# Gate and up products of three gated feed-forward blocks by Strassen's scheme: seven block products in place of eight

### What does this kernel compute?

```python
D_MODEL, SEQ, D_FF_2 = 1024, 512, 2816

def swiglu(h, wg, wu, wd):
    return (jax.nn.silu(h @ wg) * (h @ wu)) @ wd

for l in range(2):
    ...
    h = modulated_norm(x, norm_g[l, 0], sh1, sc1)
    x = x + 0.5 * g1 * swiglu(h, ffn_wg[l, 0], ffn_wu[l, 0], ffn_wd[l, 0])
    ...   # attention and pooling (l = 0), or a short convolution (l = 1)
    h = modulated_norm(x, norm_g[l, 2], sh3, sc3)
    x = x + 0.5 * g3 * swiglu(h, ffn_wg[l, 1], ffn_wu[l, 1], ffn_wd[l, 1])
```

### What does the change do?

In the last three feed-forward blocks a gate (or up) product of a unit, 1024 channels x 256 outputs by 512 tokens, is cut in two along each of its three axes. In place of eight block products (512 channels x 128 outputs by 256 tokens) seven are made, in the form with 15 additions: four sums of weight blocks for each unit (`block_sum`, DVE, 128x512 each), four sums of activation blocks once for each feed-forward block (`raw_sums`, `sums_lo`, `first_sum_lo`), and the sums of the results through PSUM accumulation, copies (`kept`, ACT) and additions (`first_block`, `fourth_block`, `second_block`, DVE) of 128x256. High and low parts are made of the sums, in seven batches of 128x1024 for a pair. The first two pairs of each of the three blocks stay as they were (`PLAIN_PAIRS`), so nine pairs in each block change. The diff is cut to its core.

```diff
+    SEVEN = [(0, 1), (1, 0), (1, 1)]
+    PLAIN_PAIRS = 2
+
+    def seven_from(l, j, g):
+        if (l, j) not in SEVEN:
+            return GROUPS[g] // 2
+        return PLAIN_PAIRS if g == 0 else 0
...
+        def raw_block(s, n, k):
+            return w_raw[:, s, :].rearrange("p (k n) -> p k n", n=PAN)[:, 4 * k:4 * k + 4, n * P:(n + 1) * P]
...
+        def first_bank(s):
+            return po[:, s, 0, 0:QT]
+
+        def third_bank(s):
+            return pm[:, 2 * s, 0:QT]
+
+        def other_bank(s):
+            return po[:, s, 1, 0:QT]
...
+            def block_product(o, batch, place, hi, lo, start=False):
+
+                wh, wl = ring_hi(batch), ring_lo(batch)
+                for k in range(4):
+                    if batch <= 3:
+                        c = slice(place * 4 * P + k * P, place * 4 * P + (k + 1) * P)
+                    else:
+                        c = slice(k * PAN + place * P, k * PAN + (place + 1) * P)
+                    pe.matmul(o, wh[:, c], hi[:, k, :], start=(start and k == 0), stop=False, skip_group_check=True)
+                    pe.matmul(o, wh[:, c], lo[:, k, :], start=False, stop=False, skip_group_check=True)
+                    mm = pe.matmul(o, wl[:, c], hi[:, k, :], start=False, stop=(k == 3), skip_group_check=True)
+                return mm
+
+            b11 = (a_hi[:, 0:4, H[0]], a_lo[:, 0:4, H[0]])
+            b21 = (a_hi[:, 4:8, H[0]], a_lo[:, 4:8, H[0]])
+            b22 = (a_hi[:, 4:8, H[1]], a_lo[:, 4:8, H[1]])
+            t1 = (a_hi[:, 0:4, H[1]], a_lo[:, 0:4, H[1]])
+            t2, t3, t4 = [(t_hi[:, m], t_lo[:, m]) for m in range(3)]
+
+            def seven_products(l, j, g, i):
+
+                ug = U_FFN[l, j, g] + 2 * i
+                w = SEVEN_FIRST[l, j, g] + i
+                e = SEVEN.index((l, j))
+                head = i == seven_from(l, j, g)
+                opening = head and g == 0
+
+                pe.wait_ge(s_x_dve, x_dve.after("lo1", w))
+                if head:
+                    pe.wait_ge(out_taken[0], ug + 2)
+                else:
+                    pe.wait_ge(s_y_act, y_act.after("silu21", w - 1))
+                block_product(first_bank(0), 1, 0, *b11, start=True).then_inc(s_y_pe, y_pe.one("p1g"))
+                block_product(third_bank(0), 1, 1, *b21, start=True).then_inc(s_y_pe, y_pe.one("p2g"))
+                pe.wait_ge(s_x_dve, x_dve.after("lo2", w))
+                if head:
+                    pe.wait_ge(out_taken[1], ug + 2)
+                else:
+                    pe.wait_ge(s_y_dve, y_dve.after("mul21", w - 1))
+                block_product(first_bank(1), 2, 0, *b11, start=True).then_inc(s_y_pe, y_pe.one("p1u"))
+                block_product(third_bank(1), 2, 1, *b21, start=True).then_inc(s_y_pe, y_pe.one("p2u"))
+
+                pe.wait_ge(s_x_dve, x_dve.after("lo3", w))
+                pe.wait_ge(s_y_dve, y_dve.after("c11g", w))
+                if opening:
+                    pe.wait_ge(s_t_dve, t_dve.after("lo2", e))
+                block_product(first_bank(0), 3, 0, *t2).then_inc(s_y_pe, y_pe.one("p6g"))
+                pe.wait_ge(s_x_dve, x_dve.after("lo4", w))
+                if not head:
+                    pe.wait_ge(s_y_dve, y_dve.after("c12g", w - 1))
+                if opening:
+                    pe.wait_ge(s_t_dve, t_dve.after("lo1", e))
+                block_product(other_bank(0), 4, 1, *t1, start=True)
+                pe.wait_ge(s_y_dve, y_dve.after("c11u", w))
+                block_product(first_bank(1), 3, 1, *t2).then_inc(s_y_pe, y_pe.one("p6u"))
+                pe.wait_ge(s_y_act, y_act.after("u2g", w))
+                if opening:
+                    pe.wait_ge(s_t_dve, t_dve.after("lo3", e))
+                block_product(first_bank(0), 4, 0, *t3).then_inc(s_y_pe, y_pe.one("p7g"))
+                pe.wait_ge(s_x_dve, x_dve.after("lo5", w))
+                if not head:
+                    pe.wait_ge(s_y_dve, y_dve.after("c12u", w - 1))
+                block_product(other_bank(1), 5, 1, *t1, start=True)
+                pe.wait_ge(s_y_act, y_act.after("u2u", w))
+                block_product(first_bank(1), 5, 0, *t3).then_inc(s_y_pe, y_pe.one("p7u"))
+                pe.wait_ge(lo_done, 2 * ug + 2)
+                pe.wait_ge(s_y_act, y_act.after("u3g", w))
+                if opening:
+                    pe.wait_ge(s_t_dve, t_dve.after("lo4", e))
+                block_product(first_bank(0), 6, 1, *t4).then_inc(s_y_pe, y_pe.one("p4g"))
+                pe.wait_ge(s_y_dve, y_dve.after("c22g", w))
+                block_product(other_bank(0), 6, 0, *b22).then_inc(chunk_done, 2)
+                pe.wait_ge(lo_done, 2 * ug + 4)
+                pe.wait_ge(s_y_act, y_act.after("u3u", w))
+                block_product(first_bank(1), 7, 1, *t4).then_inc(s_y_pe, y_pe.one("p4u"))
+                pe.wait_ge(s_y_dve, y_dve.after("c22u", w))
+                block_product(other_bank(1), 7, 0, *b22).then_inc(chunk_done, 2)
...
+                    if (l, j) in SEVEN:
+                        for i in range(1, seven_from(l, j, g)):
+                            product(0, i * 2 + u0, DK, a_hi, a_lo)
+                            product(1, i * 2 + u0 + 1, DK, a_hi, a_lo)
+                        for i in range(seven_from(l, j, g), n // 2):
+                            seven_products(l, j, g, i)
+                    else:
+                        with pe.Fori(0 if g else 1, n // 2) as i:
+                            product(0, i * 2 + u0, DK, a_hi, a_lo)
+                            product(1, i * 2 + u0 + 1, DK, a_hi, a_lo)
...
+            def seven_taken(l, j, g, i):
+
+                un = U_FFN[l, j, g] + 2 * i
+                w = SEVEN_FIRST[l, j, g] + i
+                head = i == seven_from(l, j, g)
+                more = i + 1 < GROUPS[g] // 2
+
+                def ahead(batch):
+                    if more:
+                        block_hi(batch, l, j, g, i + 1)
+
+                def kept(step, s, q, after):
+                    act.wait_ge(s_y_pe, y_pe.after(after, w))
+                    act.activation(ev[:, 1, q * QT:(q + 1) * QT], first_bank(s), ACT.Copy)\
+                        .then_inc(s_y_act, y_act.one(step))
+
+                if not head:
+                    act.wait_ge(s_y_dve, y_dve.after("c12g", w - 1))
+                kept("u1g", 0, 0, "p1g")
+                if not head:
+                    act.wait_ge(s_y_dve, y_dve.after("mul1", w - 1))
+                    hidden_hi(l, j, g, i - 1)
+                    act.wait_ge(s_y_dve, y_dve.after("c12u", w - 1))
+                elif g == 0:
+                    act.wait_ge(out_taken[1], un + 2)
+                    hidden_hi(l, j, g, i - 1)
+                kept("u1u", 1, 2, "p1u")
+                if head:
+                    for batch in range(5, 8):
+                        block_hi(batch, l, j, g, i)
+                ahead(1)
+                kept("u2g", 0, 0, "p6g")
+                ahead(2)
+                kept("u2u", 1, 2, "p6u")
+                kept("u3g", 0, 1, "p7g")
+                if not more:
+                    next_hi(un + 2, 0)
+                ahead(3)
+                kept("u3u", 1, 3, "p7u")
+                ahead(4)
+                act.wait_ge(s_y_pe, y_pe.after("p4g", w))
+                act.activation(ev[:, 0, 2 * QT:3 * QT], first_bank(0), ACT.Silu).then_inc(s_y_act, y_act.one("silu21"))
+                ahead(5)
+                ahead(6)
+                if not more:
+                    next_hi(un + 3, 1)
+                act.wait_ge(s_y_dve, y_dve.after("c22g", w))
+                act.activation(ev[:, 0, 3 * QT:4 * QT], ev[:, 0, 3 * QT:4 * QT], ACT.Silu)\
+                    .then_inc(s_y_act, y_act.one("silu22"))
+                ahead(7)
+                act.wait_ge(s_y_dve, y_dve.after("c12g", w))
+                act.activation(ev[:, 0, 0:2 * QT], ev[:, 0, 0:2 * QT], ACT.Silu).then_inc(s_y_act, y_act.one("silu1"))
+                if not more:
+                    act.wait_ge(s_y_dve, y_dve.after("mul1", w))
+                    hidden_hi(l, j, g, i)
...
+                    if ahead is not None and v >= 2:
+                        ahead(v)
+                    elif v < 2 or (more and (v == 2 or then is None)):
...
+            def block_sum(step, l, j, g, i):
+
+                w = SEVEN_FIRST[l, j, g] + i
+                c = step[-1]
+                s = "gu".index(c)
+                if step[:2] == "s3":
+                    dve.wait_ge(s_x_dve, x_dve.after("lo1" if c == "g" else "lo2", w))
+                    out_, a, b, op = raw_block(s, 0, 0), raw_block(s, 0, 0), raw_block(s, 1, 0), ALU.subtract
+                elif step[:2] == "s2":
+                    dve.wait_ge(s_x_dve, x_dve.after("s3" + c, w))
+                    out_, a, b, op = sum_block(s), raw_block(s, 1, 1), raw_block(s, 0, 0), ALU.subtract
+                elif step[:2] == "s4":
+                    dve.wait_ge(s_x_dve, x_dve.after("s2" + c, w))
```

(248 more changed lines are left out.)

83 lines of the change are left out of this document (79 added, 4 removed).

### What does the profiler show before the change?

One profiled execution on the slowest core, in us unless ns is written; L12 is line 12 of the kernel. 1 busy time (PEld: TensorE's weight loads), 2 busy tenths in 40 slices (PEclk: granted clock), 3 DMA queues, 4 the chain that ended last, 5 costly groups with the idle time before them and its releaser, 6 DMA issues.

```text
span 2705.9 us, 32623 instructions
## 1 busy us (share of the span) xinstructions
PE 2690.2 (99%) x13009; PEld 2258.7 (83%) x13009; DVE 1433.3 (53%) x1607; ACT 939.5 (35%) x1179; POOL 71.2 (3%) x119
## 2 busy tenths in 40 slices
PE   8999999999999999999999999999999999999999
PEld 7888988888888888888878888888888888888887
DVE  7677554686667675657565333363333454533333
ACT  5555532433223422224554222243222332432222
POOL 1000000000000000001300000000000000000000
PEclk9999999999999999999999999999999999999999
DMA  4111222565555465654122322233322222233222
GB/s 142 63 62 62 79 94 94 180 224 206 198 198 178 149 210 201 216 186 129 56 70 87 100 93 93 91 96 99 103 93 93 94 94 95 93 104 97 93 93 78
DMA packets 257887, 323.73 MB, mean 120 GB/s; under 512 B 5766, under 2 KB 248708, under 8 KB 249604
## 3 DMA queue, kind: packets, MB, share of 16 engines
q1 hardware_dynamic: 245904, 245.12, 28.5%
q0 software_dynamic: 9216, 75.50, 7.5%
q10 hardware_dynamic: 2676, 1.84, 0.2%
HBM read 320.34 MB, written 2.10 MB: 119 GB/s over the span
## 4 chain that ended last, share of the span: by engine, by line
PE 99%; ACT 0%; DVE 0%; DMA 0%; issue 0%; ACTq 0%; DVEq 0%
PE po L674 25%; PE po L675 25%; PE po L676 25%; PE po L844 2%; PE pm L874 2%; PE po L846 1%; PE po L845 1%; PE po L743 1%; PE po L745 1%; PE po L758 1%; PE po L777 1%; PE po L791 1%; PE po L786 1%; PE po L836 1%; PE po L837 1%; PE po L838 1%
## 5 line engine op out<-in xcount | busy, mean ns | idle before, releaser
L1964 DVE TENSOR_TENSOR w_lo<-w_raw,w_hi 128x1024 fp32r<-128x1024 f32 x472 | 562.0, 1221 | 447.1 <-ACT w_hi L1344 446.3
L1344 ACT ACTIVATE w_hi<-w_raw 128x1024 fp32r<-128x1024 f32 x470 | 476.7, 1051 | 883.4 <-PE po L676 862.6
L674 PE MATMUL po<-a_hi,w_hi 128*128 128x512 f32 x1840 | 716.2, 389 | 0.0
L676 PE MATMUL po<-a_hi,w_lo 128*128 128x512 f32 x1840 | 715.9, 389 | 0.0
L675 PE MATMUL po<-a_lo,w_hi 128*128 128x512 f32 x1840 | 715.8, 389 | 0.0
L674 PEld LDWEIGHTS po<-a_hi,w_hi 128*128 128x128 f32 x1840 | 345.4, 188 | 71.7
L675 PEld LDWEIGHTS po<-a_lo,w_hi 128*128 128x128 f32 x1840 | 345.4, 188 | 71.6
L676 PEld LDWEIGHTS po<-a_hi,w_lo 128*128 128x128 f32 x1840 | 345.4, 188 | 71.5
L674 PE MATMUL po<-b_hi,w_hi 128*128 128x512 f32 x1008 | 392.7, 390 | 0.0
L676 PE MATMUL po<-b_hi,w_lo 128*128 128x512 f32 x1008 | 392.2, 389 | 0.0
L675 PE MATMUL po<-b_lo,w_hi 128*128 128x512 f32 x1008 | 392.2, 389 | 0.0
(11 more groups left out here) (398 smaller groups left out, 2917.9 us busy)
## 6 DMA issues: line engine op xcount, KB each, us to landing
ada_in<-in_w_ada_dram POOLq DMA_DIRECT2D x64, 1152.0 KB, 5.5
w_raw<-in_ffn_wg_dram SPq DMA_DIRECT2D x44, 1024.0 KB, 5.3
w_raw<-in_ffn_wu_dram SPq DMA_DIRECT2D x44, 1024.0 KB, 5.3
w_raw<-in_w_ff_dram SPq DMA_DIRECT2D x32, 1024.0 KB, 5.7
w_raw<-in_ffn_wd_dram SPq DMA_DIRECT2D x32, 1024.0 KB, 5.1
w_raw<-in_w_in_dram SPq DMA_DIRECT2D x27, 1024.0 KB, 5.1
w_raw<-in_ffn_wd_dram SPq DMA_DIRECT2D x16, 768.0 KB, 4.9
w_raw<-in_w_in_c_dram SPq DMA_DIRECT2D x12, 1024.0 KB, 5.0
```

The costliest lines, as they stand in the source:

```text
L674: pe.matmul(o, wh, hi[:, k, :], start=(k == ks[0]), stop=False)
L676: mm = pe.matmul(o, wl, hi[:, k, :], start=False, stop=(k == ks[-1]))
L1344: act.activation(w_hi[:, s, part], w_raw[:, s, part], ACT.Copy).then_inc(hi_done, 1)
L1964: dve.tensor_tensor(w_lo[:, s, part], w_raw[:, s, part], w_hi[:, s, part].bitcast(F32), ALU.subtract).then_inc(lo_done, 1)
```

### How fast was the old version?

| | before |
| --- | --- |
| median time of three runs | 2708.33 us |
| span of the profiled execution | 2705.9 us |
| lowest and highest of the three runs | 2707.94, 2709.14 us |
| own time of the profiled execution beside its span | not listed apart from these |
| PE busy (share of the span), matmuls | 2690.2 us (99%), 13009 |
| PEld (weight loads, overlapping PE) | 2258.7 us (83%) |
| DVE busy, instructions | 1433.3 us (53%), 1607 |
| ACT busy, instructions | 939.5 us (35%), 1179 |
| DMA moved | 323.73 MB, mean 120 GB/s |

### What happened to the run time?

Run time went up by 1.3%.

The changed kernel takes 2742.28 us (median of four runs, 2740.27 to 2744.42) against 2708.14 us before: ratio 1.0126, 95% interval 1.0112 to 1.0140. The change makes the kernel slower by 34 us.

What follows compares the result with a forecast made beforehand. The prediction took TensorE's matmuls to set the time: 2708.3 - 45 (matmul time) + 18 (first-pair waits) + 4 (activation sums) = about 2686 us, with 2667 to 2707 us holding it 8 times in 10.

Steps and rivals of the forecast that it cites:

- Matmul time: TensorE, 27 changed pairs: 168 matmuls of 256 columns replace 96 of 512, 21.8 to 20.1 us a pair, about 45 us gained.
- VectorE in mid-group: VectorE's low parts, sums, additions and products in a mid-group pair: about 19.3 us against TensorE's 20.1 us, just fitting.
- The first changed pair of a group: Low parts 5 to 7 add 3.7 us on VectorE; late fourth block's addition stalls TensorE 2 us in nine groups, 18 us.
- The activation sums after the norm: Sums after each norm, ahead of Silu, cost perhaps 1 to 2 us in each of three blocks: 4 us.
- The way to a slower kernel: VectorE's in-order chain brings a pair to 23 us: 27 x 1.2 us more, 2741 us; slower by over 0.2%: chance 0.14.

### Why was the prediction wrong?

The prediction was 2708.3 - 45 (matmuls) + 18 (first pairs) + 4 (activation sums) = 2686 us, and 2742.3 us was measured. The 18 us are the term that failed.

**Matmul time.** The prediction took 168 matmuls of 256 columns at 0.119 us in place of 96 of 512 at 0.227 us: 1.7 us less in each of 27 pairs, 45 us in all. This was right: later pairs of a group take 20.16 us against 21.8 us before, 1.6 us less. A block product less saves 12.5% of the columns but 7% of the time, since half-width matmuls cost 0.120 us and not 0.113 us.

**VectorE in mid-group.** The prediction counted 19.3 us a pair, just below TensorE's 20.1 us. Measured were 18.2 us: the pieces have the durations that it took, but their records overlap a little. TensorE doesn't wait there at all.

**The first changed pair of a group: the step that failed.** The prediction said that the last three of the pair's seven low parts (5 to 7) come on top of VectorE's work there, that this brings it to 21.8 us, and that TensorE therefore waits some 2 us in each of nine groups, 18 us in all. (As written, 19.3 + 3.7 is 23.0 us; 21.8 is right for the six first pairs that have no hidden low part, that of the activations for the down product, to make.) TensorE lost 28.4 - 20.2 = 8.2 us in each, 74 us in all: 5.7 us of standing still (51.6 us in the nine) and, after each, 1.4 to 2.6 us at half clock, some 20 us in all. The 18 us were a sum of VectorE's work, and left out what that work waits for. In this pair the raw weight buffers come free late (low part 6 is done 8.8 us after the pair's first matmul). The next pair's load, 5.4 to 5.7 us from issue to landing, can be issued only then, and both ScalarE and VectorE have their work on that load standing, in program order, before small steps of 0.4 us that TensorE needs for the pair at hand. In the later pair looked at, the load leaves 0.5 us after the pair's first matmul and not 8.9 us after it, and TensorE never waits.

**The main cause of the measured outcome** is this late load, met in order by the two queues. With the load of the second changed pair of each group left out, and all of VectorE's work kept, the kernel took 2679.4 us, 63 us less than the changed kernel and 29 us less than the one before. With six of eight weight sums cut to a sliver and the loads kept (timed once), VectorE had 76 us less to do and the kernel still took 2739.8 us, with 51.1 us of the same waits. With nothing left out, but low parts 5 to 7 made before two steps that wait for TensorE, it took 2719.4 us, 23 us less: in six of the nine groups the load left 2.4 us earlier, TensorE's wait there was 2.5 us shorter and the pair 3.5 us shorter with the clock's share; in the other three the load left only 0.5 us earlier, and they gained 1 us together. It isn't ScalarE's order alone: with its two steps put behind the copies, the kernel took 2746.1 us, and TensorE waited 61.8 us for VectorE instead of 51.6 us for ScalarE.

**VectorE's own share.** Of the 18 us there is a little: with the load left out TensorE waited 6.1 us for VectorE's addition that makes the fourth result block (0.4 us of work in PSUM, which has to be read before TensorE goes on there), 0.7 us each time, and first pairs still took 21.3 to 21.7 us, 1.2 to 1.5 us over the others, 11 us in all. With the load out, the prediction's sum (2686 us) missed by 7 us, about what lies between 18 and 11.

**The activation sums after the norm.** Set at 4 us; measured 1.9 us in three waits for a weight's low part.

**The way to a slower kernel.** The prediction gave 2741 us if VectorE's chain brought every pair to 23 us. The time was met by luck, since the reason is not the measured one: 18 of the 27 pairs are at 20.16 us, and the loss sits in the nine first pairs.

**Clock.** The prediction had no term for it. In the kernel before, the granted clock is 1.00 in the mean from 100 to 2700 us. After, each of the nine waits is followed by 0.50 (1.2 GHz). With 24 matmuls whose result nobody reads put in each wait the clock stayed at 1.00 and the kernel took 2731.7 us: 10.6 us came back of some 20. Of the rest, 5.8 us went into new waits for VectorE's fourth-block addition, which the slow stretch had covered. The Trainium skill (TensorE: Matmul & The Clock Gate, Part 1) says that an idle TensorE falls back to 1.2 GHz and that activity releases the throttle; the trace agrees, with 5.7 us of standing still and 0.22 us for each of the next matmuls in place of 0.12.

### What carries over to other kernels?

Count an engine's work in the steady state, but for the first iteration of a group write down when each buffer comes free, when its load is then issued, and what stands behind the wait for it in every in-order queue: here 63 us hung on a load that left some 9 us into its pair and held TensorE up for 5.7 us, nine times. A step of 0.4 us that the bottleneck engine needs for the present iteration belongs in front of any wait for the next one's data; when two queues meet the same load, moving it in one of them only moved the wait here (2746.1 us), and issuing the load earlier took time off (2719.4 us). A wait of some 6 us on a TensorE that is otherwise busy cost more than its length, here 8 us.

### What did the runs show of the hardware?

- At granted clock 0.50 a 256-column matmul of this kind costs 0.213 us, 256 columns at 1.2 GHz, with no addition; at 1.00 it costs 0.120 us, that is 0.107 plus 13 ns. The 13 ns, the same as in 0.227 us for 512 columns at 1.00 (0.213 plus 13 ns), are thus hidden at the low clock. The Trainium skill (TensorE: Matmul & The Clock Gate, Part 1, "Wait — 56ns, not 53.3ns?") has the same pattern with an addition of about 2.5 ns; here, for float32r with a weight load before each matmul, it is 13 ns, and the measurement decides. What makes up the 13 ns was not tried.
- A short wait needn't bring the low clock at once. In the run with the earlier issue TensorE stood still from 1582.7 to 1585.9 us, went on at 0.12 us a matmul, and only from 1587.2 us at 0.21 us (granted clock 0.50). In the same run two waits of 3.0 us (ending at 1714.8 and 2496.9 us) were followed by no low clock at all, and one of 3.15 us (ending at 2625.4 us) by low clock at once.
- Matmuls that do no useful work and fill a wait give back less than the clock they save, if the next engine is late anyway: 10.6 of about 20 us.
